# Sample scores made ahead of the prompt's index projections, and single gate matmuls in the sample's attention

## The chip, the cores and the metric

One NeuronCore of a Trainium2 chip runs the whole program in one launch. The metric is device time in microseconds (us), lower is better. Engines are named as in the profile: PE (TensorE), DVE (VectorE), ACT (ScalarE), POOL (GpSimd), SP (SyncE, which here only issues DMAs).

## The reference, cut to what matters

One step of a two-layer decoder for a prompt of 1024 rows and a sample group of 8 x 4 = 32 rows, all float32. The change touches the first mixer of layer 0:

```python
def ab_mixer(h, pos, w_in, w_out, lb, glr_norm_w, s0, attend):
    aq, ak, av, iq, ik, iw, bq, bf, bi, bg = jnp.split(h @ w_in, list(IN_OFFSETS), axis=-1)
    ...
    qi = rope(iq.reshape(B, T, IDX_HEADS, IDX_DIM), pos)
    ki = rope(ik, pos)
    att = attend(q, k, v, qi, ki, iw).reshape(B, T, A_Q)
def index_scores(qi, wi, ki):
    s = jnp.einsum('bthd,bsd->bths', qi, ki) * (IDX_DIM ** -0.5)
    return jnp.einsum('bths,bth->bts', jax.nn.relu(s), wi * (IDX_HEADS ** -0.5))
```

Each query keeps the 256 keys with the highest index score and attends over those. A sample query scores 8192 cached index keys, found through a page table, and 4 new ones; the chosen rows of the key and value caches are gathered. A prompt query scores the prompt's own keys. Beside this runs a gated recurrence with inputs bq, bf, bi, bg; bf goes through f = lb + (1 - lb) sigmoid(bf), key = (1 - lb) sigmoid(-bf).

## The kernel before

The program is a row of stages; within a stage each engine has its own list of instructions, written out by hand, and semaphores order them. No engine enters a stage before all have left the one before. Row tiles have 128 rows: eight for the prompt (`NT`), and a ninth of 32 for the sample. The stages that matter:

- `load_normalised` (line 177) brings x in, normalises each tile and turns it into `hT`; `lower_bound` makes lb.
- `project_rows(["iq", "ik"])`: a job is one chunk of 512 columns (72 for ik with iw) by one tile: eight matmuls over the depth (line 433). ACT copies the result out (line 459), POOL applies rope to iq, ik, aq and ak (lines 502, 508), PE turns the rotated tile, ACT copies that. SP loads each chunk's weights (`w_chunk`, 2 MB, line 386) one chunk ahead, and stores finished tiles. The sample's iq and iw go to DRAM and back.
- `score_sample` (line 1313): the page table comes in as eight small copies (line 1343), DVE makes row numbers (`index`, line 1425), POOL gathers 32 blocks of cached index keys, and for each PE turns it (line 1385) and multiplies (line 1393), DVE applies relu and sums (lines 1449, 1453).
- `select_sample` with `project_rows([av, bi, bg, aq, ak], scores=True)`: two things side by side. DVE takes the best 256 of each quarter of a query's scores (32 rounds from line 1533 on), merges the four lists, and then starts the threshold search for the prompt. PE projects the five chunks, and in the first 24 jobs also makes the prompt's index scores, two steps per job.
- `attend_sample`: POOL gathers the chosen key rows, later the value rows, through a ring of 12 slots. PE turns each of 64 pairs of keys into one bank (line 1893), ACT copies the bank out (line 1834), and after four pairs PE scores them (line 1904). In between PE makes the gate projections of bf and bq, 192 matmuls of 352 columns (line 1920). Then softmax, and 16 value products (line 1915).

The threshold search finds the prompt's 256th score of each row bit by bit: a pass counts, for six tiles, the scores above a candidate (line 637). The sign and bits 30 to `EARLY_BIT` (21) are done at the end of the selection, the bits down to `LATE_BIT` (4) in the attention before the key logits are needed, the last four later, then the masks.

To merge the lists DVE needs them on other partitions. SP moves them; where in SP's list that happens is set by a job number:

```python
    def move_lists(sp):
        sp.wait_ge(found, 1)
        for a in range(4):
            sp.dma_start(cand[:, a, :], best[a * NS:(a + 1) * NS, :]).then_inc(cand_landed, 16)
        sp.wait_ge(counted, 1)
```

`moves={3 * (NT + 1) + 1: move_lists}` is the second job of aq. At the second job of a chunk SP first issues the next chunk's load, and that waits for the chunk before to be projected: `sp.wait_ge(projected, (NT + 1) * (i - 1))`.

Of the kernel before, what the change touches and what calls it, by code (L numbers as in the profile page):

```python
# [12 lines left out]
P = 128  # L13
# [163 lines left out]
def load_normalised(k, ctx, block):  # L177


    io, ps = k.io, k.ps  # L180
    rows = k.sb(ctx, "x_rows", [P, 3, D])
    square = k.sb(ctx, "x_square", [P, D])
    stat = k.sb(ctx, "x_stat", [P, 3, 3])
    landed = k.sem_ring(ctx, "x_landed", 3)
    tables, rooted, scaled, turned, copied = k.sems(ctx, "tables", "rooted", "scaled", "turned", "copied")

    @block.sync
    def _(sp):
        for r in range(NT + 1):
            n = rows_of(r)  # L190
            if r >= 3:
                sp.wait_ge(turned, r - 2)
            src = io["x_prompt"][0, r * P:(r + 1) * P, :] if r < NT else io["x_sample"].rearrange("b t d -> (b t) d")
            sp.dma_start(rows[0:n, r % 3, :], src).then_inc(landed[r % 3], 16)
        table = io["c_rope"].rearrange("t a d -> t (a d)")
        sp.dma_start(k.rope[:, 0:NT, :], table[0:SEQ].rearrange("(r p) n -> p r n", p=P)).then_inc(tables, 16)
        sp.dma_start(k.rope[0:NS, NT, :], table[SEQ:R]).then_inc(tables, 16)
        sp.dma_start(k.part[:], io["c_part"]).then_inc(tables, 16)
        sp.wait_ge(tables, 48)

    @block.scalar
    def _(act):
        for r in range(NT + 1):
            n, s = rows_of(r), r % 3
            act.wait_ge(landed[s], 16 * (r // 3 + 1))
            if r >= 3:
                act.wait_ge(scaled, r - 2)
            act.activation(square[0:n], rows[0:n, s, :], ACT.Square, accum_out=stat[0:n, s, 0:1])
            act.drain()
            act.activation(stat[0:n, s, 1:2], stat[0:n, s, 0:1], ACT.Sqrt, bias=k.eps[0:n, 0:1], scale=1.0 / D).then_inc(rooted, 1)  # L210

    @block.vector
    def _(dve):
        def copy(r):

            n, b = rows_of(r), 2 * (r % 2)
            dve.wait_ge(turned, r + 1)
            src = ps[:, b:b + 2, :].rearrange("p b (d n) -> p (b d) n", n=P)
            dve.tensor_tensor(k.hT[:, :, r * P:r * P + n], src[:, :, 0:n], k.mix_w[0][:, :, None].broadcast_to([P, KD, n]),
                              ALU.mult).then_inc(copied, 1)  # L220

        for r in range(NT + 1):
            n, s = rows_of(r), r % 3
            dve.wait_ge(rooted, r + 1)
            dve.reciprocal(stat[0:n, s, 2:3], stat[0:n, s, 1:2])
            dve.drain()
            dve.tensor_scalar(rows[0:n, s, :], rows[0:n, s, :], stat[0:n, s, 2:3], None, ALU.mult).then_inc(scaled, 1)
            if r:
                copy(r - 1)
        copy(NT)  # L230

    @block.tensor
    def _(pe):
        for r in range(NT + 1):
            n = rows_of(r)
            pe.wait_ge(scaled, r + 1)
            if r >= 2:
                pe.wait_ge(copied, r - 1)
            for d in range(KD):
                at = (d % 4) * P  # L240
                m = pe.transpose(ps[:, 2 * (r % 2) + d // 4, at:at + n], rows[0:n, r % 3, d * P:(d + 1) * P],
                                 k.ident[0:n, 0:n])
            m.then_inc(turned, 1)


# [81 lines left out]
def project_rows(k, ctx, block, chunks, scores=False, moves=None):  # L327
# [7 lines left out]
    jobs = [(c, r) for c in chunks for r in range(NT + 1)]  # L335
# [5 lines left out]
    if scores:  # L341

        index = k.index = PromptScores(k, ctx)
        assert all(c not in rotated for c, _ in jobs[0:len(index.steps) // 2])

    def score_steps(j):
        return range(2 * j, 2 * j + 2) if scores and 2 * j < len(index.steps) else range(0)
# [9 lines left out]
    def dest(c, r):  # L357

        if r == NT:
            return {"ak": io["k_sample"], "av": io["v_sample"], "ik": io["kidx_sample"], "aq": k.scratch["q_s"],  # L360
                    "iq": k.scratch["iq_s"], "bi": k.scratch["bi"][SEQ:R], "bg": k.scratch["bg"][SEQ:R]}[c]
# [10 lines left out]
    projected, taken, roped, turned, copied, iw_stored = k.sems(  # L372
        ctx, "projected", "taken", "roped", "turned", "copied", "iw_stored")
# [6 lines left out]
    def _(sp):  # L380
        def load(i):
            c = chunks[i]
            if i >= 2:

                sp.wait_ge(projected, (NT + 1) * (i - 1))
            sp.dma_start(w[:, i % 2, :, 0:width[c]], w_in[:, :, COL[c]:COL[c] + width[c]]).then_inc(w_landed[i % 2], 16)

        load(0)
        for j, (c, r) in enumerate(jobs):
            i = j // (NT + 1)  # L390
# [13 lines left out]
        if "ik" in chunks:  # L404
            sp.wait_ge(taken, len(jobs))
            sp.dma_start(k.scratch["iw_s"], k.iw[0:NS, NT, :]).then_inc(iw_stored, 16)
            sp.wait_ge(iw_stored, 16)
# [4 lines left out]
    def _(pe):  # L412
        def turn(j):
# [3 lines left out]
            if scores and t == 0:  # L417
                pe.wait_ge(index.rectified, len(index.steps))
# [7 lines left out]
        for j, (c, r) in enumerate(jobs):  # L426
            i, n = j // (NT + 1), rows_of(r)
# [10 lines left out]
            for u in score_steps(j):  # L438
                index.tensor(pe, u)
# [43 lines left out]
    def _(pool):  # L483
        if scores:
            for u in range(len(index.steps)):
                index.pool(pool, u)
        for j, (c, r) in enumerate(jobs):
            if c not in rotated:
                continue
# [118 lines left out]
EARLY_BIT = 21  # L608
LATE_BIT = 4


class BestKeys:
# [22 lines left out]
    def counts(self, dve, op):  # L635
        for n, i in enumerate(self.tiles):
# [23 lines left out]
    def masks(self, dve):  # L660
        k = self.k
        self.counts(dve, ALU.is_gt)
        dve.tensor_scalar(self.count[:], self.count[:], -1.0, float(TOPK), ALU.mult, ALU.add)
        dve.drain()
        for n, i in enumerate(self.tiles):
# [647 lines left out]
def score_sample(k, ctx, block):  # L1313

    io, ps = k.io, k.ps
    N = BD * 4
    E16 = PAGE // 8
    pages = k.sb(ctx, "pages", [P, N], I32)
# [12 lines left out]
    newq = k.sb(ctx, "new_query", [NS, TD])  # L1331
    g_landed = k.sem_ring(ctx, "keys_landed", 4)
    pt_landed, small_landed, placed = k.sems(ctx, "pt_landed", "small_landed", "placed")
# [3 lines left out]
        "new_summed", "new_turned", "new_ready", "sc_turned", "sc_copied", "zeroed", "reduced")  # L1337

    @block.sync
    def _(sp):  # L1340
        src = io["page_table"].rearrange("b (k i) -> i b k", i=16)
# [3 lines left out]
        iq = k.scratch["iq_s"].rearrange("r (h d) -> r h d", h=H)  # L1345
        for a in range(2):
            sp.dma_start(iq2[:, :, a, :], iq).then_inc(small_landed, 16)
        sp.dma_start(wb[:].rearrange("p q h -> p (q h)"),
                     k.scratch["iw_s"].rearrange("(o q) h -> o (q h)", o=1).broadcast_to([P, NS * H])).then_inc(small_landed, 16)
        sp.dma_start(newb[:], io["c_newbias"]).then_inc(small_landed, 16)  # L1350
# [4 lines left out]
        sp.wait_ge(placed, 16)  # L1355

    @block.gpsimd
    def _(pool):
        view = io["cache_kidx"][0].rearrange("g (s e) d -> (g s) (e d)", s=8)
        pool.wait_ge(indexed, 1)  # L1360
        for j in range(N):
# [5 lines left out]

    @block.tensor
    def _(pe):
        pe.wait_ge(small_landed, 64)  # L1370
        for h in range(H):
            m = pe.transpose(ps[:, 7, h * NS:(h + 1) * NS], iq2[:, h].rearrange("p a d -> p (a d)"), k.ident[0:NS, 0:NS])
        m.then_inc(iq_turned, 1)
        pe.wait_ge(blocks_made, 1)
        pe.matmul(ps[0:NS, 6, 0:NS * H].rearrange("p (b q) -> p b q", b=BD), k.ikT[0:DH, SEQ:R],
                  bd[0:DH, :, 0].rearrange("p b t h -> p b (t h)"), start=True, stop=True).then_inc(new_scored, 1)
# [20 lines left out]
        for j in range(N + 1):  # L1397
            if j < N:
                turn(j)
            if j:  # L1400
                multiply(j - 1)
        pe.wait_ge(new_summed, 1)
# [11 lines left out]
    def _(act):  # L1414
        for j in range(N):
# [5 lines left out]

    @block.vector
    def _(dve):
        dve.wait_ge(pt_landed, 128)
        dve.tensor_scalar(index[:], pages[:], 8.0, k.part[:, 0:1], ALU.mult, ALU.add).then_inc(indexed, 1)
        dve.memset(bd[:], 0.0)
        dve.memset(k.found[:, QUARTER:QUARTER + TD], UNSEEN)
        dve.drain()
        dve.memset(newp[0:1, 0:1], 0.0).then_inc(zeroed, 1)
        dve.wait_ge(iq_turned, 1)  # L1430
        for a in range(2):
            rows = slice(a * DH, (a + 1) * DH)
            src = ps[rows, 7, 0:H * NS].rearrange("p (h b t) -> p h b t", h=H, b=BD)
# [220 lines left out]
def attend_sample(k, ctx, block):  # L1654
# [160 lines left out]
    def _(act):  # L1815
# [42 lines left out]
        for j in range(len(pairs)):  # L1858
            copy_keys(j)
            if j >= 2 * KD and j % (2 * KD) == 0:  # L1860
                forget(j // (2 * KD) - 1)
# [990 lines left out]
```

## Time and profile before

| | |
|---|---|
| three runs, us | 3284.7, 3287.24, 3288.15; median 3287.24 |
| profiled execution, us | 3285.84, span 3284.0 |
| busy over the span | PE 2955.7 (90%), DVE 1711.3 (52%), ACT 785.5 (24%), POOL 492.2 (15%) |
| front | to 243.67 us |
| selection | 243.67 to 624.4 us |
| sample's attention | 624.4 to 867.04 us |
| all stages after it | 867.04 to 3284.0 us |

Times in the trace count from the start of the span. PE's share over the whole span says little about the three stages named, each of which has its own order of waits. In a row of the timeline, what stands in brackets is the idle time of that engine before the instruction, and what ended it. A float32 matmul is recorded as two.

### The profile page before, as it was taken

The numbers are of one execution on the slowest core, as the hardware profiler recorded it, in microseconds if no ns is written. First come the engines' busy times: TensorE is split into PE (matmuls) and PEld (weight loads), VectorE is DVE, ScalarE is ACT, GpSimd is POOL, SyncE is SP. The second block draws the span as 40 slices with busy tenths as digits, with TensorE's granted clock in tenths as the row PEclk, the third lists the DMA queues.
The fourth block names the chain that finished last, engine by engine and source line by source line (L and its number), as shares of the span: only waits on it lengthen the run. The fifth ranks groups of instructions, "written<-read, shape, count | busy, mean of one in ns | idle before, by whom it ended". The sixth has DMA issues, their size and how long they took to land. (4 is left out here: it accounts for less than half of the span.)

```text
span 3284.0 us, 41974 instructions
## 1 busy us (share of the span) xinstructions
PE 2955.7 (90%) x17344; PEld 2528.2 (77%) x17344; DVE 1711.3 (52%) x2105; ACT 785.5 (24%) x1121; POOL 492.2 (15%) x490
## 2 busy tenths in 40 slices
PE   6898999889688869999999999993699999999988
PEld 3593444464366749899999999892499999999988
DVE  2059998987476553433433343647633334344454
ACT  2132441142255511311111111320211111111232
POOL 1422335566442221000000000000000000000000
PEclk8899999899899979999999999996799999999999
DMA  2252120356511132111111111111011111111011
GB/s 90 59 155 79 53 80 8 112 166 184 184 34 37 35 105 68 56 52 40 47 45 52 39 52 34 33 33 52 31 40 51 52 40 52 40 52 40 28 51 68
DMA packets 160300, 207.62 MB, mean 63 GB/s; under 512 B 17127, under 2 KB 121231, under 8 KB 160094
## 3 DMA queue, kind: packets, MB, share of 16 engines
q1 hardware_dynamic: 145253, 154.38, 14.6%
q0 software_dynamic: 14848, 50.34, 5.2%
q8 instruction: 156, 2.56, 0.3%
q14 instruction: 43, 0.34, 0.0%
HBM read 182.13 MB, written 22.78 MB: 62 GB/s over the span
## 5 line engine op out<-in xcount | busy, mean ns | idle before, releaser
L1998 PE MATMUL ps<-h_split,w_split 128*128 128x352 f32 x7488 | 1215.5, 324 | 17.6 <-DVE w_split L2468 8.2
L1998 PEld LDWEIGHTS ps<-h_split,w_split 128*128 128x128 f32 x7488 | 1206.2, 189 | 24.5 <-issue 12.2
L1998 PE MATMUL ps<-hidden,w_split 128*128 128x352 f32 x3456 | 566.1, 323 | 0.0
L1998 PEld LDWEIGHTS ps<-hidden,w_split 128*128 128x128 f32 x3456 | 558.0, 188 | 0.0
L433 PE MATMUL ps<-w_chunk,hT 128*128 128x512 f32 (+3 forms) x1008 | 402.0, 553 | 26.7 <-DMA w_chunk<-in_w_in 26.7
L433 PEld LDWEIGHTS ps<-w_chunk,hT 128*128 128x128 f32 (+1 forms) x1008 | 169.9, 183 | 234.4 <-issue 202.8
L2506 DVE TENSOR_TENSOR xT<-xT,ps 128x1056 f32<-128x1056 f32 x176 | 220.5, 1253 | 203.0 <-PE ps L1998 202.8
L2485 DVE TENSOR_TENSOR hT<-hT,ps 128x1056 f32<-128x1056 f32 x44 | 55.0, 1254 | 361.2 <-PE ps L1998 361.2
L2359 ACT CAST w_split<-hT 128x2048 fp32r<-128x2048 f32 (+1 forms) x82 | 145.4, 1773 | 388.1 <-PE ps L1998 388.1
L2468 DVE TENSOR_TENSOR w_split<-hT,w_split 128x2048 fp32r<-128x2048 f32 (+1 forms) x82 | 175.0, 2134 | 80.4 <-ACT w_split L2359 79.2
L2495 DVE TENSOR_TENSOR hT<-hT,ps 128x1056 f32<-128x1056 f32 x44 | 55.2, 1255 | 233.4 <-PE ps L1998 233.4
L2380 ACT ACTIVATE hT<-hT 128x1056 f32<-128x1056 f32 x44 | 47.9, 1088 | 441.7 <-DVE hT L2485 441.6
L2385 ACT CAST hidden<-hT 128x1056 fp32r<-128x1056 f32 x44 | 47.3, 1075 | 421.0 <-DVE hT L2495 421.0
L1920 PE MATMUL ps<-hT,w_gate_tile 128*128 128x352 f32 x384 | 128.4, 470 | 0.0
L637 DVE TENSOR_SCALAR_CACHE_REDUCE score_hits<-xT,threshold 128x384 uint8<-128x384 f32 (+1 forms) x132 | 116.1, 941 | 1.8
L459 ACT ACTIVATE raw<-ps 128x512 f32<-128x512 f32 (+3 forms) x63 | 34.2, 543 | 317.4 <-PE ps L433 317.4
L1920 PEld LDWEIGHTS ps<-hT,w_gate_tile 128*128 128x128 f32 x384 | 68.8, 193 | 40.7 <-issue 14.4
L1998 PE MATMUL ps<-mix_split,w_out_split 128*128 128x352 f32 x576 | 98.8, 330 | 0.0
L502 POOL TENSOR_TENSOR rope_part<-raw,rope 128x512 f32<-128x512 f32 (+3 forms) x72 | 73.9, 1046 | 163.1 <-ACT raw L459 161.9
L1998 PEld LDWEIGHTS ps<-mix_split,w_out_split 128*128 128x128 f32 x576 | 94.2, 193 | 0.1
L1034 DVE COPY_PREDICATED g_att<-g_level,ps 128x512 f32<-128x512 int32 (+1 forms) x67 | 47.9, 714 | 80.2 <-PE ps L878 76.1
L598 POOL TENSOR_TENSOR xT<-xT 128x384 f32<-128x384 f32 (+5 forms) x42 | 70.5, 1679 | 101.7 <-ACT xT L588 99.6
(339 smaller groups left out, 3107.1 us busy)
## 6 DMA issues: line engine op xcount, KB each, us to landing
hT<-in_w_up SPq DMA_DIRECT2D x44, 1024.0 KB, 5.1
hT<-in_w_down SPq DMA_DIRECT2D x22, 1024.0 KB, 4.8
w_chunk<-in_w_in SPq DMA_DIRECT2D x6, 2048.0 KB, 8.4
hT<-in_w_ple_gate SPq DMA_DIRECT2D x16, 512.0 KB, 3.8
x_rows<-in_x_prompt SPq DMA_DIRECT2D x8, 512.0 KB, 4.5
w_gate_tile<-in_w_in SPq DMA_DIRECT2D x8, 512.0 KB, 5.3
w_out_raw<-in_w_out SPq DMA_DIRECT2D x8, 512.0 KB, 4.3
x_rows<-in_x_prompt SPq DMA_DIRECT2D x16, 256.0 KB, 2.6
```

The lines of the kernel that those rows point to most:

```text
L433: m = pe.matmul(ps[0:n, j % 4, 0:width[c]], hT[:, d, r * P:r * P + n], w[:, i % 2, d, 0:width[c]], start=d == 0, stop=d == KD - 1)
L502: pool.tensor_tensor(part[0:n, a, 0:cols].rearrange("p (h t d) -> p h t d", h=heads, t=2), v, table[:, a, :, :][:, None, :, :].broadcast_t ...
L598: pool.tensor_tensor(sc, sc, self.relu[:, u % 2, 0:(i + 1) * P], ALU.add).then_inc(self.summed, 1)
L637: dve.tensor_scalar(self.hit(i), mask_of(self.k, i), self.cand[:, n:n + 1].bitcast(F32), None, op, ALU.add, accum_out=self.count[:, n:n + 1])
L1034: dve.copy_predicated(att[0:n, :, 0:n], level[0:n, lvl, 0:n][:, None, :].broadcast_to([n, BH, n]), src).then_inc(placed, 1)
L1920: m = pe.matmul(ps[:, 4 * (i % 2) + n, 0:GC], w[:, i % 2, d, :], hT[:, d, n * GC:(n + 1) * GC], start=d == 0, stop=d == KD - 1)
L1998: m = pe.matmul(out, w[a], x[b][:, g * GC:(g + 1) * GC], start=first and i == 0, stop=last and i == 2)
L2359: act.copy(ws[:, slot, 0, 0:cols], raw_flat(k, slot, cols)).then_inc(w_high, 1)
L2468: dve.tensor_tensor(ws[:, slot, 1, 0:cols], raw_flat(k, slot, cols), ws[:, slot, 0, 0:cols].bitcast(F32), ALU.subtract).then_inc(w_ready, 1)
L2485: dve.tensor_tensor(grouped(gate[:, i, :]), grouped(rstd), bank_cols(ps, 3 * i), ALU.mult).then_inc(gate_taken, 1)
L2495: dve.tensor_tensor(grouped(exact), grouped(gate[:, i, :]), bank_cols(ps, 3 * i), ALU.mult).then_inc(drained, 1)
L2506: dve.tensor_tensor(x, x, bank_cols(ps, 3 * (d % 2)), ALU.add).then_inc(drained, 1)
```

## The change

1. The stages `load_normalised` and `project_rows(["iq", "ik"])` are gone. `score_sample` now brings in the sample's rows first, projects only their iq and ik, ropes them on POOL between the fourth and the fifth gather, and normalises the prompt's tiles one by one between the key steps (PE turns them at odd steps, DVE scales and copies, ACT takes the square root). The sample's index queries no longer go through DRAM.
2. The chunks iq and ik of the prompt (eight tiles each) come first in the selection's `project_rows`; the prompt's score steps begin at job 18 in place of 0. `move_lists` stays at the second job of aq.
3. `EARLY_BIT` goes from 21 to 9 and `LATE_BIT` from 4 to 0: 23 passes in the selection, 9 in the attention, none later. Four of the six masks are made ahead of the logits.
4. In the attention the gates are issued one at a time from one stream (`gates(n)`), nine ahead of the first keys; the ring has 16 slots in place of 12. The affine steps of f and key move from POOL to ACT, which puts them behind pairs 12, 32 and 52.

```diff
@@ project_rows
-    jobs = [(c, r) for c in chunks for r in range(NT + 1)]
+    jobs = [(c, r) for c in chunks for r in range(NT if c in ("iq", "ik") else NT + 1)]
+    starts = [jobs.index((c, 0)) for c in chunks] + [len(jobs)]
...
+        plain = starts[[c not in rotated for c in chunks].index(True)]
+        first = plain + LAG - 1
...
-                sp.wait_ge(projected, (NT + 1) * (i - 1))
+                sp.wait_ge(projected, starts[i - 1])
...
             for u in score_steps(j):
+                if u == 0:
+                    pe.wait_ge(copied, unplain)
                 index.tensor(pe, u)
...
-EARLY_BIT = 21
-LATE_BIT = 4
+EARLY_BIT = 9
+LATE_BIT = 0
@@ score_sample, SP
+        sp.dma_start(rows[0:NS, 0, :], io["x_sample"].rearrange("b t d -> (b t) d")).then_inc(x_landed[0], 16)
+        sp.dma_start(w_iq, w_in[:, :, COL["iq"]:COL["iq"] + 512]).then_inc(w_landed[0], 16)
+        sp.dma_start(k.part[:], io["c_part"]).then_inc(pt_landed, 16)
         for s in range(8):
             sp.dma_start(pages[s:P:8, :].rearrange("p (b k) -> p b k", b=BD), src,
                          allow_slow_non_contiguous=True).then_inc(pt_landed, 16)
...
@@ score_sample, PE
+        turn_x(0)
+        pe.wait_ge(x_copied, 1)
+        project(0, w_iq, 512)
+        project(1, w_ik, IK_COLS)
+        turn(0)
+        turn_x(1)
+        turn(1)
+        turn_x(2)
...
+        for j in range(2, N + 2):
+            if j > 2 and j % 2 and LEAD + j // 2 - 1 <= NT:
+                turn_x(LEAD + j // 2 - 1)
+            if j < N:
+                turn(j)
+            if j == 2:
+                pe.wait_ge(taken, 2)
+            if j - 2 < N - 1:
+                multiply(j - 2)
@@ select_sample
-    project_rows(k, ctx, block, chunks, scores=True, moves={3 * (NT + 1) + 1: move_lists})
+    project_rows(k, ctx, block, chunks, scores=True, moves={2 * NT + 3 * (NT + 1) + 1: move_lists})
@@ attend_sample, DVE
         best.search(dve, EARLY_BIT - 1, LATE_BIT)
+        best.masks(dve, 0, SOONER)
...
-        best.search(dve, LATE_BIT - 1, 0)
...
-        best.masks(dve)
+        best.masks(dve, SOONER, len(best.tiles))
@@ attend_sample, PE
+        gates(9)
+        for m in range(len(groups)):
+            for quarter in range(QUARTERS):
+                turn_keys(QUARTERS * m + quarter)
+                gates(1)
+                if quarter == 1 and m:
+                    score_keys(m - 1)
+            gates(1)
+        gates(1)
+        score_keys(len(groups) - 1)
...
+        gates(15)
+        pe.wait_ge(scaled, 2)
...
+        gates(6)
+        pe.wait_ge(probs_copied, 2)
+        pe.wait_ge(v_landed, 32)
...
+        for m in range(len(groups)):
+            weigh_values(m)
+            gates(6)
@@ build
-                    k.stage((load_normalised,), (lower_bound,))
-                    k.stage((project_rows, ["iq", "ik"]))
...
-                    k.stage((score_sample,))
-                    k.stage((select_sample, ["av", "bi", "bg", "aq", "ak"]))
+                    k.stage((lower_bound,), (score_sample,))
+                    k.stage((select_sample, ["iq", "ik", "av", "bi", "bg", "aq", "ak"]))
```

SP's list in the selection, around the lists, before (`scratch_bg` are the stores of bg's tiles, `w_chunk` the load of a chunk's weights, here ak's):

```order
L386 DMA w_chunk<-in_w_in 128x8x512
L403 DMA scratch_bg<-raw 128x512 x7
L403 DMA scratch_bg<-raw 32x512
L386 DMA w_chunk<-in_w_in 128x8x512
L1520 DMA cand<-best 32x256 x4
L1523 DMA span_of_part<-span 32x2 x4
```

The same place now:

```order
L323 DMA w_chunk<-in_w_in 128x8x512
L340 DMA scratch_bg<-raw 128x512 x7
L340 DMA scratch_bg<-raw 32x512
L323 DMA w_chunk<-in_w_in 128x8x512
L1613 DMA cand<-best 32x256 x4
L1616 DMA span_of_part<-span 32x2 x4
```

The order around the lists is the one of before; the chunks iq and ik stand ahead of all of it.

PE in the attention, one group of four key pairs before (`gathered`: a turn of four transposes; `w_gate_tile`: gates; `gathered_keysT`: the score of the group):

```order
L1904 MATMUL ps<-gathered_keysT,q_among_zeros 32x128 x16
L1893 MATMUL ps<-ident,gathered 128x128 x4
L1920 MATMUL ps<-hT,w_gate_tile 128x352 x2
L1893 MATMUL ps<-ident,gathered 128x128 x4
L1920 MATMUL ps<-hT,w_gate_tile 128x352 x2
L1893 MATMUL ps<-ident,gathered 128x128 x4
L1920 MATMUL ps<-hT,w_gate_tile 128x352 x2
L1893 MATMUL ps<-ident,gathered 128x128 x4
```

The same now, one group:

```order
L1986 MATMUL ps<-ident,gathered 128x128 x4
L2020 MATMUL ps<-hT,w_gate_tile 128x352
L1986 MATMUL ps<-ident,gathered 128x128 x4
L2020 MATMUL ps<-hT,w_gate_tile 128x352
L1997 MATMUL ps<-gathered_keysT,q_among_zeros 32x128 x16
L1986 MATMUL ps<-ident,gathered 128x128 x4
L2020 MATMUL ps<-hT,w_gate_tile 128x352
L1986 MATMUL ps<-ident,gathered 128x128 x4
L2020 MATMUL ps<-hT,w_gate_tile 128x352 x2
```

A turn has one gate behind it in place of none or two, the score has moved behind the second turn, and a group has five gates in place of six.

SP at the start of the program's second stage, now (`kT` and `qT` are the rooms that hold x and iq's weights for a while):

```order
L1307 DMA kT<-in_x_sample 32x1024
L1308 DMA qT<-in_w_in 128x8x512
L1309 DMA part_const<-in_c_part 128x2
L1311 DMA pages<-in_page_table 16x32x1 x8
L1314 DMA w_ik<-in_w_in 128x8x72
```

The page copies, which stood alone at the start of a stage, stand behind a load of 2 MB.

## Rows read from the trace of the kernel before

**Rows 1.** timeline, PE: the next stage's first matmul (columns: start us, us, engine, line)

```profile
867.04 0.80 PE L824 MATMUL ps<-kT,qT 64*128 64x128 f32 x4 [7.97 <-PEq L124]
```

**Rows 2.** timeline, DVE, start of the selection

```profile
243.67 2.30 DVE L1533 MAX8 best<-found 128x8 f32<-128x2052 f32 x1 [0.87 <-PEq L124]
```

**Rows 3.** timeline, PE, first projection

```profile
47.02 11.42 PE L433 MATMUL ps<-w_chunk,hT 128*128 128x512 f32 x20 [11.44 <-DMA w_chunk<-in_w_in]
```

**Rows 4.** timeline, PE, start of the sample's scores

```profile
146.80 1.06 PE L1372 MATMUL ps<-ident,iq_twice 32*128 32x32 f32 x8 [12.55 <-DMA new_bias<-in_c_newbias]
153.85 1.37 PE L1393 MATMUL ps<-iq_blocks,keysT 128*128 128x64 f32 x8
```

**Rows 5.** timeline, DVE, lists and search passes of the selection

```profile
496.10 0.67 DVE L1562 TENSOR_TENSOR xT<-cand 32x512 f32<-32x512 f32 x1
...
548.63 0.06 DVE L643 MEMSET threshold<- 128x6 f32 x1
...
616.56 0.61 DVE L637 TENSOR_SCALAR_CACHE_REDUCE xT<-xT,threshold 128x384 uint8<-128x384 f32 x1
...
622.41 0.23 DVE L1628 COPY slots<-ps 128x64 f32<-128x64 f32 x1
```

**Rows 6.** timeline, POOL, its last rope

```profile
616.58 1.25 POOL L508 TENSOR_TENSOR rot<-rope_part 32x512 f32<-32x512 f32 x1
```

**Rows 7.** timeline, DVE in the sample's attention

```profile
753.49 0.42 DVE L1780 COPY prob_rows<-ps 128x256 f32<-128x256 f32 x1 [25.56 <-PE ps L1965]
```

**Rows 8.** timeline, SP, first issues of the program's second stage

```profile
6.07 13.32 SPq L194 DMA_DIRECT2D x_rows<-in_x_prompt  x6
```

**Rows 9.** DMA issues (KB each, median us from issue to landing)

```profile
w_chunk<-in_w_in SPq DMA_DIRECT2D x6, 2048.0 KB, 8.4
pages<-in_page_table SPq DMA_DIRECT2D x8, 2.0 KB, 2.6
cand<-best SPq DMA_DIRECT2D x4, 32.0 KB, 7.3
```

**Rows 10.** timeline, SP, the lists

```profile
483.86 2.70 SPq L1520 DMA_DIRECT2D cand<-best  x4
```

**Rows 11.** timeline, ACT, copies of projected tiles

```profile
56.75 0.60 ACT L459 ACTIVATE raw<-ps 128x512 f32<-128x512 f32 x1 [19.72 <-PE ps L433]
...
107.02 0.60 ACT L459 ACTIVATE raw<-ps 128x512 f32<-128x512 f32 x1 [6.23 <-PE ps L433]
...
114.44 0.59 ACT L459 ACTIVATE raw<-ps 32x512 f32<-32x512 f32 x1 [6.35 <-PE ps L433]
...
130.69 0.18 ACT L458 ACTIVATE iw<-ps 128x8 f32<-128x8 f32 x1 [1.39 <-PE ps L433]
```

**Rows 12.** timeline, PE, one group of key pairs

```profile
648.35 0.60 PE L1893 MATMUL ps<-ident,gathered 128*128 128x128 f32 x4
649.62 1.08 PE L1904 MATMUL ps<-gathered_keysT,q_among_zeros 128*32 128x128 f32 x32 [0.68 <-ACT gathered_keysT L1834]
650.63 0.66 PE L1893 MATMUL ps<-ident,gathered 128*128 128x128 f32 x4
...
652.31 0.60 PE L1893 MATMUL ps<-ident,gathered 128*128 128x128 f32 x4
652.75 1.35 PE L1920 MATMUL ps<-hT,w_gate_tile 128*128 128x352 f32 x4
```

**Rows 13.** timeline, PE, from the key logits to the values

```profile
753.39 10.92 PE L1920 MATMUL ps<-hT,w_gate_tile 128*128 128x352 f32 x36
...
772.12 1.07 PE L1915 MATMUL ps<-gathered,q_among_zeros 128*32 128x512 f32 x8
```

**Rows 14.** timeline, PE, beside ACT's first sigmoids

```profile
669.27 0.66 PE L1893 MATMUL ps<-ident,gathered 128*128 128x128 f32 x4 [0.71 <-ACT gathered_keysT L1834]
```

**Rows 15.** timeline, POOL, gathers of values

```profile
773.49 0.95 POOL L1749 DMA_INDIRECT gathered<-in_cache_v,slot_row  x1 [12.71 <-PE ps L1915]
...
848.05 0.95 POOL L1749 DMA_INDIRECT gathered<-in_cache_v,slot_row  x1 [0.30 <-issue]
```

More of the change, by code:

```diff
@@ L172, in load_constants @@
     k.lb_logit = [k.vec[:, 8 * KD + i * BH:8 * KD + (i + 1) * BH] for i in range(2)]
[L177 to L243, printed above, removed]
@@ L343, in project_rows @@
         index = k.index = PromptScores(k, ctx)
-        assert all(c not in rotated for c, _ in jobs[0:len(index.steps) // 2])
+        plain = starts[[c not in rotated for c in chunks].index(True)]
+        first = plain + LAG - 1
+        assert all(c not in rotated for c, _ in jobs[plain:first + len(index.steps) // 2])
     def score_steps(j):
-        return range(2 * j, 2 * j + 2) if scores and 2 * j < len(index.steps) else range(0)
+        at = 2 * (j - first) if scores else 0
+        return range(at, at + 2) if scores and 0 <= at < len(index.steps) else range(0)
     nth_rot, nth_store = {}, {}
@@ L371, in project_rows @@
     stored = k.sem_ring(ctx, "rows_stored", RAW)
-    projected, taken, roped, turned, copied, iw_stored = k.sems(
-        ctx, "projected", "taken", "roped", "turned", "copied", "iw_stored")
+    projected, taken, roped, turned, copied = k.sems(ctx, "projected", "taken", "roped", "turned", "copied")
+    chunk_of = [i for i in range(len(chunks)) for _ in range(starts[i], starts[i + 1])]
+    unplain = sum(starts[0] <= j < plain for j in nth_rot) if scores else 0
     def stores_before(j):
@@ L416, in turn @@
             pe.wait_ge(roped, t + 1)
-            if scores and t == 0:
+            if scores and t == unplain:
                 pe.wait_ge(index.rectified, len(index.steps))
@@ L483, in _ @@
     def _(pool):
-        if scores:
-            for u in range(len(index.steps)):
-                index.pool(pool, u)
         for j, (c, r) in enumerate(jobs):
+            if scores and j == plain:
+                for u in range(len(index.steps)):
+                    index.pool(pool, u)
             if c not in rotated:
@@ L633, in hit, with counts @@
         return self.hits[:, mask_offset(i):mask_offset(i + 1)]
-    def counts(self, dve, op):
-        for n, i in enumerate(self.tiles):
+    def counts(self, dve, op, first=0, last=None):
+        for n, i in list(enumerate(self.tiles))[first:last]:
             dve.tensor_scalar(self.hit(i), mask_of(self.k, i), self.cand[:, n:n + 1].bitcast(F32), None,
@@ L658, in search, with masks @@
             dve.drain()
-    def masks(self, dve):
+    def masks(self, dve, first, last):
         k = self.k
-        self.counts(dve, ALU.is_gt)
-        dve.tensor_scalar(self.count[:], self.count[:], -1.0, float(TOPK), ALU.mult, ALU.add)
+        self.counts(dve, ALU.is_gt, first, last)
+        some = self.count[:, first:last]
+        dve.tensor_scalar(some, some, -1.0, float(TOPK), ALU.mult, ALU.add)
         dve.drain()
-        for n, i in enumerate(self.tiles):
+        for n, i in list(enumerate(self.tiles))[first:last]:
             w, x = (i + 1) * P, mask_of(k, i)
@@ L1359, in _, with gather @@
         view = io["cache_kidx"][0].rearrange("g (s e) d -> (g s) (e d)", s=8)
[L1360 to L1361 removed]
+        def gather(j):
             if j >= 4:
@@ L1368, in _ @@
+        pool.wait_ge(indexed, 1)
+        for j in range(4):
+            gather(j)
+        pool.wait_ge(sample_table, 16)
+        rotate(0)
+        rotate(1)
+        for j in range(4, N):
+            gather(j)
     @block.tensor
     def _(pe):
[L1370 to L1374, printed above, removed]
@@ L1375, in _, with turn_x @@
-        pe.matmul(ps[0:NS, 6, 0:NS * H].rearrange("p (b q) -> p b q", b=BD), k.ikT[0:DH, SEQ:R],
-                  bd[0:DH, :, 0].rearrange("p b t h -> p b (t h)"), start=True, stop=True).then_inc(new_scored, 1)
+        def turn_x(t):
+            r = order[t]
+            n = rows_of(r)
+            pe.wait_ge(x_scaled, t + 1)
+            if t:
+                pe.wait_ge(x_copied, t)
+            if t == LEAD:
+                pe.wait_ge(new_summed, 1)
+            for d in range(KD):
+                m = pe.transpose(ps[:, 6 + d // 4, (d % 4) * P:(d % 4) * P + n], rows[0:n, t % 3, d * P:(d + 1) * P], k.ident[0:n, 0:n])
+            m.then_inc(x_turned, 1)
@@ L1378, in turn, with project @@
+        def project(n, w, cols):
+            pe.wait_ge(w_landed[n], 16)
+            for d in range(KD):
+                m = pe.matmul(ps[0:NS, 2 + n, 0:cols], hT[:, d, SEQ:R], w[:, d, :], start=d == 0, stop=d == KD - 1)
+            m.then_inc(projected, 1)
         def turn(j):
```

285 lines of the change are left out of this document (182 added, 103 removed).

## The prediction

> **What bounds the kernel now.** I read the timeline stage by stage, one engine at a time, because the change touches only the part before the next stage's first matmul at 867.04 [rows 1]; what follows is untouched and moves as one block. Times "+x" are us after DVE's first MAX8 of the selection at 243.67 [rows 2], where the front ends.
>
> In the front one thing runs after the other: projections of iq and ik (first matmul 47.02), then the sample's scores, whose first key product is at 153.85 [rows 3, 4]. In the selection DVE and PE run side by side, and DVE is the longer: it goes from +0 to the end of its last search pass, +378.7 (622.41) [rows 2, 5]. PE's part ends with POOL's last rope at 616.58 + 1.25 = +374.2 [rows 6], so the two are balanced. In the sample's attention it is the other way round: DVE's search is over early and DVE then sits idle for 25.56 us until PE delivers the key logits at 753.49 [rows 7]; PE, and later POOL's gathers of values, set that stage.
>
> **Front.** iq and ik for the prompt's eight tiles leave it; only the sample's rows are projected here. The first weights (2 MB) are issued at about 6.4, after the sample's rows (SP starts at 6.07 [rows 8]), and land 8.4 later [rows 9], at 14.8. The eight page copies are issued behind them, at some 0.68 each (four lists took 2.70 [rows 10]). On their own they take 2.6 to land, while the lists `cand`, issued right behind a 2 MB load, take 7.3 [rows 9]. By the first price the page index is there at about 15.0. The lists land about 1.5 after the load ahead of them; for eight copies I take 2.3 after it, 17.1. The other end is 20.0, twice 2.6 after the load. The Trainium skill, in "DMA: Bandwidth & Descriptors" (Queues, rings and completion order), says that each DMA engine consumes the descriptors of one queue in ring order. By that rule the early end is out and the sum stands 2.1 later than by the pages' own row; the lists' row bears it out.
>
> Then: scale, turn and copy the sample's 32 rows, about 2.6 (19.7); iq's eight matmuls from a cold start, 56.75 - 47.02 = 9.7 [rows 3, 11] (29.4); copy 0.6 (30.0); rope of 512 columns, three POOL operations of 1.25 [rows 6] (33.8), the smaller one of ik 1.5 (35.3). Before, first transpose of the sample's queries to first key product was 7.05 [rows 4], with two key turns in it where one will stand (less 1.4); a copy adds 0.5. First key product at **41.5** instead of 153.85: 112.3 earlier. From there on the loop is as before, with one key turn less (0.9) and six x turns more. A turn is eight transposes, twice the 0.44 of four (652.31 to 652.75 [rows 12]), so +5.3. DVE and ACT do the x tiles' norms under PE's work; if one 1024-wide operation per tile came out from under it, 1.2 by twice the 0.60 of 512 columns [rows 11], that would add 7. Front: -112.3 - 0.9 + 5.3 = **-107.9** (between -111 and -103).
>
> **Selection.** PE gets iq and ik first: 107.02 - 47.02 less 0.1 for the copy's start is 59.9 for iq, 130.69 - 114.44 = 16.2 for ik [rows 3, 11]. The chunk av no longer starts cold: first tile 9.7, later ones (107.02 - 56.75)/7 = 7.2, so 0 to 2.5 come back, of which I take 1.5; the wait for the copied ik adds 0.6. All that PE does after it, to the last rope, moves by **75.2** against MAX8, to +449.4. POOL's score sums move with it and stay ahead of the search.
>
> What this hits is a DMA. DVE needs `cand` at 496.10 (+252.4) [rows 5], after work that has nothing to do with PE. SP issues the lists at 483.86, the fourth three quarters of 2.70 later, and they take 7.3 [rows 9, 10]: landed by about 493.2, only 2.9 early. In SP's order they stand behind all stores of bg and the load of ak, which waits for bg's last projection; that order is kept, and bg's last projection is now 75.2 later. So DVE, which had no wait there, **idles 75.2 - 2.9 = 72.3 us**. Nobody waits for DVE meanwhile; but the search is queued behind the lists. The list work then ends at 548.63 - 243.67 + 72.3 = +377.3 [rows 5].
>
> From there come 23 passes instead of 11. Beside POOL's rope one takes (616.56 - 548.63)/10 = 6.79, without it 622.41 - 616.56 = 5.85 [rows 5]. Rope lasts until +449.4: 10.6 passes; the other 12.4 take 72.5. DVE ends at **+521.8**, against +378.7: **+143.1** (between +134, all passes at 5.85, and +150). PE has been idle for some 70 us by then. The twelve passes moved here stood in the attention's cover of 25.56 and later; taking them away there frees nothing by itself, and the four masks made ahead of the logits lie in the same idle time.
>
> **Attention.** Before, a group of four key pairs is three quarters of turn and two gates (650.63 to 652.31: 1.68, later ones 1.62), one bare turn of 1.27 (648.35 to 649.62, with the 0.68 that PE waits for ACT's copy) and a score of 1.01: about 7.2 [rows 12]. With single gates (0.61 each: 10.92/18, two records to a gate [rows 13]) the turn and one gate are 1.05, shorter than the round trip turn - copy - turn of 1.27, which therefore paces two quarters; one is 0.44 + 0.61 + 1.01 = 2.06, one 0.44 + 1.21 = 1.65. Sum 6.2: -1.0 per group, -16.0 in all. Against it: nine gates ahead of the keys, 5.5, half of which lies in the wait for the first keys (+2.8), and ACT's insertions at three places; the present one cost PE 0.71 [rows 14], three of three pieces each I put at 1.2 more. Logits at 753.4 - 12.0 = 741.4. From there to the first values were 18.7 with 27 gates [rows 13]; 21 make it 15.1: 756.5.
>
> The values are paced by POOL: 0.95 + 0.30 per gather when undisturbed, but (848.05 - 773.49)/51 = 1.46 in the mean [rows 15], 10.8 us lost beside DVE's scans and masks. With 16 slots 47 gathers remain after the first product instead of 51; four of six masks have moved ahead, so I put the loss at 6.2 (0 to 10.8). Last gather: 757.5 + 47 x 1.25 + 6.2 = 822.5. Before, 19.0 followed it (six gates, ACT, SP's stores); the gates are now finished earlier (81 left, 6 per product, 13.5 of 16 products), so only landing, last product and the read-out are left, 8.5. Next stage at 831.0 instead of 867.0: **-36.0** (-28 to -41).
>
> **Sum.** -107.9 + 143.1 - 36.0 = -0.8. The profiled execution took 3285.84 (span 3284.0), 1.4 below the median 3287.24: 3285.0 there, **3286** as a median.
>
> **Rivals.**
> *The lists are not late (faster).* If DVE met no wait at `cand`, the list work would end at +305 as now, 21.3 passes fit beside rope, and DVE would end at +459.6: 62 less, **3225**. For it speaks only that DVE has no wait there now [rows 5]; against it SP's order of issue, which puts the lists behind bg. Chance 0.08.
> *The turn's round trip is longer (slower).* There is one bank for turned keys, as before, but now nothing but one gate covers the copy, and ACT has more to do. If a turn with one gate took as long as with two, 1.62, 32 quarters lose 0.35: +11.2, **3298**; from 1.50 on the result is slower. For it: ACT's extra pieces; against: 1.27 was measured with the same copy [rows 12]. Chance 0.14. The pages at 20.0, or rope slowing all passes, reach the same side: 0.11 together.
> *Terms at their good ends (a little faster).* No loss to the gathers, the pages at 15.0, more passes without rope: 3262 to 3280. Chance 0.24.
>
> **How the numbers follow.** Within 0.2% (6.6 us, about what a measurement of this kernel can tell from no change): the forecast, 0.43. Faster: 0.08 + 0.24 = 0.32. Slower: 0.14 + 0.11 = 0.25. The ends of the three terms, all on one side, give 3269 and 3306; a little is added below for gains of which the trace shows nothing: **3262 to 3306**, which leaves out the first rival and a tail on each side.
>
> **What would show it.** First MAX8 near 136; DVE idle some 72 us before the first merge of `cand`, put down to that DMA, which is issued just after bg's last projection; PE without matmuls for 70 us before the attention; the next stage some 209 us after the selection's last pass (245 before). The forecast is wrong if `cand` lands before DVE arrives (then 3225), if MAX8 begins later than 142, or if the key phase keeps 7 us per group.

## The result, and the profile after

| | before | after |
|---|---|---|
| median, us (4 runs each) | 3285.97 (3283.25 to 3288.15) | 3305.11 (3304.87 to 3310.21) |
| span of the profiled execution | 3284.0 | 3303.0 |
| front, to the first MAX8 | 243.67 | 143.51 |
| selection, from there to the last search pass | 378.74 | 529.07 |
| attention, from there to the next stage | 244.63 | 214.18 |
| all after it | 2416.96 | 2416.24 |

The ratio is 1.0062, 95% interval 1.0045 to 1.0080: slower by 0.6%, where no change was forecast. The wait that the forecast rested on is there, but each of the three terms of its sum was off by five to eight us, all toward slower.

The timeline of DVE after, from the start of the selection to its end:

```profile
143.51 2.30 DVE L1626 MAX8 best<-found 128x8 f32<-128x2052 f32 x1 [1.41 <-PEq L125]
...
472.42 1.57 DVE L1655 TENSOR_TENSOR xT<-cand 32x512 f32<-32x512 f32 x1 [71.11 <-DMA cand<-best]
...
521.88 0.06 DVE L578 MEMSET threshold<- 128x6 f32 x1
...
672.58 0.23 DVE L1721 COPY slots<-ps 128x64 f32<-128x64 f32 x1
```

DVE stands idle for 71.11 us before the first merge of the lists, and a DMA ended it; before there was no wait in that place [rows 5]. SP, at the same place:

```profile
462.41 0.32 SPq L340 DMA_DIRECT2D scratch_bg<-raw  x1
462.78 0.43 SPq L323 DMA_DIRECT2D w_chunk<-in_w_in  x1
463.25 2.68 SPq L1613 DMA_DIRECT2D cand<-best  x4
```

The lists go out behind the last store of bg and the load of ak, 319.7 us after the first MAX8; before it was 240.2 [rows 2, 10]. On PE:

```profile
598.84 0.27 PE L1740 MATMUL ps<-new_count,fold 128*32 128x4 f32 x2
673.37 0.23 PE L1742 MATMUL ps<-ident,new_matrix 32*32 32x32 f32 x1 [74.26 <-DVE new_matrix L1727]
```

PE is through at 599 and waits 74.26 us for DVE. After the lists have landed, the selection's end is set by DVE alone.

What the forecast did not have stands in three places. First, ACT, PE and SP where the prompt's ik is projected:

```profile
222.21 0.43 SPq L323 DMA_DIRECT2D w_chunk<-in_w_in  x1
223.36 1.91 SPq L337 DMA_DIRECT2D out_kidx_prompt<-rot  x2
```

```profile
230.75 0.18 ACT L393 ACTIVATE iw<-ps 128x8 f32<-128x8 f32 x1 [5.74 <-DMA out_kidx_prompt<-rot]
```

```profile
232.52 0.47 PE L355 MATMUL ps<-ident,rot 128*128 128x128 f32 x1 [2.46 <-POOL rot L443]
232.79 3.53 PE L366 MATMUL ps<-w_chunk,hT 128*128 128x72 f32 x16
236.11 0.42 PE L355 MATMUL ps<-ident,rot 128*128 128x128 f32 x1
236.32 7.98 PE L366 MATMUL ps<-w_chunk,hT 128*128 128x512 f32 x16
```

Stores of ik's small tiles, issued behind av's load of 2 MB, are late; ACT may not overwrite the ring of three tiles and waits 5.74, POOL and PE behind it. PE's next matmuls are slower too: 3.53 for sixteen that take 1.90 in the other tiles.

Second, two search passes beside POOL's rope, and the end of the last pass (DVE, then POOL):

```profile
570.64 1.27 DVE L572 TENSOR_SCALAR_CACHE_REDUCE xT<-xT,threshold 128x1024 uint8<-128x1024 f32 x1
571.84 0.08 DVE L572 DVE_READ_ACCUMULATOR xT<-xT,threshold 128x1 f32 x1
572.00 0.63 DVE L590 TENSOR_SCALAR threshold_flip<-count 128x6 int32<-128x6 f32 x1
572.70 1.15 DVE L592 SCALAR_TENSOR_TENSOR threshold<-threshold,threshold_flip 128x6 int32<-128x6 int32 x1
573.94 0.61 DVE L572 TENSOR_SCALAR_CACHE_REDUCE xT<-xT,threshold 128x384 uint8<-128x384 f32 x1
...
580.00 1.15 DVE L592 SCALAR_TENSOR_TENSOR threshold<-threshold,threshold_flip 128x6 int32<-128x6 int32 x1
581.25 0.61 DVE L572 TENSOR_SCALAR_CACHE_REDUCE xT<-xT,threshold 128x384 uint8<-128x384 f32 x1
...
672.09 0.17 DVE L590 TENSOR_SCALAR threshold_flip<-count 128x6 int32<-128x6 f32 x1
672.34 0.17 DVE L592 SCALAR_TENSOR_TENSOR threshold<-threshold,threshold_flip 128x6 int32<-128x6 int32 x1
```

```profile
571.33 2.50 POOL L437 TENSOR_TENSOR rope_part<-raw,rope 128x512 f32<-128x512 f32 x2 [3.40 <-ACT raw L394]
573.97 1.28 POOL L443 TENSOR_TENSOR rot<-rope_part 128x512 f32<-128x512 f32 x1
578.63 2.49 POOL L437 TENSOR_TENSOR rope_part<-raw,rope 128x512 f32<-128x512 f32 x2 [3.39 <-ACT raw L394]
581.27 1.27 POOL L443 TENSOR_TENSOR rot<-rope_part 128x512 f32<-128x512 f32 x1
```

The counts themselves are not slowed. The two small operations at a pass's end take 0.63 and 1.15 in place of 0.17 each (the lengths at 672.09 and 672.34, where POOL is idle), and the second ends where a POOL operation ends, at 573.8 and 581.1. From one pass to the next it is 581.25 - 573.94 = 7.31, which is also POOL's 578.63 - 571.33 = 7.30, PE's time for one tile.

Third, the end of the attention (SP, then PE):

```profile
873.43 0.32 SPq L1821 DMA_DIRECT2D scratch_gq<-iqT  x1
873.79 4.42 SPq L1824 DMA_DIRECT2D scratch_gb<-xT  x4
```

```profile
878.30 1.04 PE L2008 MATMUL ps<-gathered,q_among_zeros 128*32 128x512 f32 x2 [1.72 <-DMA gathered<-in_cache_v,slot_row]
881.18 1.91 PE L2008 MATMUL ps<-gathered,q_among_zeros 128*32 128x512 f32 x2 [1.84 <-DMA gathered<-in_cache_v,slot_row]
883.02 1.97 PE L2073 MATMUL ps<-ident,gathered_keysT 128*128 128x128 f32 x8
886.76 0.80 PE L760 MATMUL ps<-kT,qT 64*128 64x128 f32 x4 [1.77 <-PEq L125]
```

The last gather is issued at 874.24 and used at 881.18, while five stores, some 2.6 MB, go out beside it.

### The profile page after: what moved, and what is told of

Same layout as the page of the kernel before. It is cut to its first block and busy times, and to the rows that moved or that the text cites. A ratio compares the mean times of both kernels' runs of the same rounds, so it can differ in the third digit from the quotient of the medians.

```text
span 3303.0 us, 41927 instructions
## 1 busy us (share of the span) xinstructions
PE 2944.7 (89%) x17340; PEld 2519.4 (76%) x17340; DVE 1720.6 (52%) x2108; ACT 790.0 (24%) x1124; POOL 475.1 (14%) x482
## 5 line engine op out<-in xcount | busy, mean ns | idle before, releaser
L366 PE MATMUL ps<-w_chunk,hT 128*128 128x512 f32 (+2 forms) x976 | 393.5, 558 | 15.7 <-DMA w_chunk<-in_w_in 15.7
L572 DVE TENSOR_SCALAR_CACHE_REDUCE xT<-xT,threshold 128x384 uint8<-128x384 f32 (+1 forms) x138 | 121.4, 942 | 2.2
L394 ACT ACTIVATE raw<-ps 128x512 f32<-128x512 f32 (+2 forms) x61 | 33.5, 549 | 299.0 <-PE ps L366 299.0
L2083 PEld LDWEIGHTS ps<-mix_split,w_out_split 128*128 128x128 f32 x576 | 94.2, 193 | 0.1
L437 POOL TENSOR_TENSOR rope_part<-raw,rope 128x512 f32<-128x512 f32 (+2 forms) x68 | 71.0, 1065 | 138.3 <-ACT raw L394 137.4
```

The costliest lines, as they stand in the source:

```text
L366: m = pe.matmul(ps[0:n, j % 4, 0:width[c]], hT[:, d, r * P:r * P + n], w[:, i % 2, d, 0:width[c]], start=d == 0, stop=d == KD - 1)
L437: pool.tensor_tensor(part[0:n, a, 0:cols].rearrange("p (h t d) -> p h t d", h=heads, t=2), v, table[:, a, :, :][:, None, :, :].broadcast_t ...
L572: dve.tensor_scalar(self.hit(i), mask_of(self.k, i), self.cand[:, n:n + 1].bitcast(F32), None, op, ALU.add, accum_out=self.count[:, n:n + 1])
L2083: m = pe.matmul(out, w[a], x[b][:, g * GC:(g + 1) * GC], start=first and i == 0, stop=last and i == 2)
```

## The experiments

All kernels are the changed kernel with the edit shown; each computes everything. The runs e1 to e4 shared 13 runs of the kernel before, median 3286.69, the runs e5 to e8 nine, median 3286.70. Stage lengths are from the profiled execution of each.

**e1_early_lists**

```diff
+    def move_spans(sp):
         sp.wait_ge(counted, 1)
...
-    project_rows(k, ctx, block, chunks, scores=True, moves={2 * NT + 3 * (NT + 1) + 1: move_lists})
+    project_rows(k, ctx, block, chunks, scores=True, moves={34: move_lists, 39: move_spans})
```

Expected: 

> Changed kernel, with SP moving the lists at job 34 (first of bg) and the spans at job 39, so neither waits for bg's last projection. Theory (the wait for cand costs what it idles): the 71.1 us of DVE's wait go; cand lands before DVE arrives near 401, the list work ends near 453 instead of 521.9. 23 passes then start beside POOL's rope, which the changed trace shows to hold a pass at 7.3 us, so about 20 passes until 597 and 3 more at 5.87: the selection ends near 617 instead of 672.6, the run near 3305 - 56 = 3249. Rival (another wait takes the place: SP held by the lists' semaphores keeps the stores of bi and bg back, and ACT and PE stand): PE's last projection comes later than 597 and the gain is under 30 us.

Measured: 3253.82 us, ratio to before 0.9899 (0.9883 to 0.9916). DVE in e1:

```profile
401.80 0.43 DVE L1653 SCALAR_TENSOR_TENSOR row<-row,offset_u 128x256 f32<-128x256 f32 x1
402.14 0.67 DVE L1657 TENSOR_TENSOR xT<-cand 32x512 f32<-32x512 f32 x1
...
620.34 0.23 DVE L1723 COPY slots<-ps 128x64 f32<-128x64 f32 x1
```

The wait is gone, and the run is 51.3 us shorter than the changed kernel. The selection takes 476.2 in place of 529.1, 52.9 less. Of the 71.1 us that DVE had idled, some 18 did not come back, and most of them went into the list work, which takes 61.35 in place of 49.46 (forecast: done near 453; it was 463.5). Two things are new there. DVE's list work ends before POOL has masked the last of the prompt's scores, and DVE waits 5.60 for it; with late lists that wait was hidden. And the merge now runs beside POOL's score sums, where some operations of 0.41 with two inputs take over 2 us, as in the first of these rows:

```profile
406.63 2.30 DVE L1663 TENSOR_TENSOR xT<-xT 32x256 f32<-32x256 f32 x1
...
463.49 0.06 DVE L578 MEMSET threshold<- 128x6 f32 x1 [5.60 <-POOL xT L538]
```

The 23 passes take 156.9 in place of 150.7: the first five meet little of rope (5.87 to 6.83), the next 14 take 7.06 to 7.48. SP was not held: PE's last work of the selection before DVE's end is at 599.77, in the changed kernel at 598.84. The first theory holds, with a second and smaller wait in part of the place; the lists' place alone turns the change from 0.6% slower to 1% faster. Removing the wait is worth 51, not the 71 that it idles nor the 62 of the forecast's first rival.

**e2_fewer_passes**

```diff
-EARLY_BIT = 9
+EARLY_BIT = 14
```

Expected: 

> Changed kernel with EARLY_BIT 14 in place of 9: 18 search passes in the selection, 14 in the attention; lists as late as in the changed kernel. Theory (the selection ends with DVE, PE long idle, and the attention has room for passes since DVE waited 41.58 us for the logits there): the five passes leave the part without rope, 5 x 5.87 = 29.3 us less, about 3276. Rival (the attention has no room for them, or PE sets the selection's end): under 10 us less.

Measured: 3277.67 us, ratio 0.9973 (0.9964 to 0.9983), 27.4 less than the changed kernel. The selection is 29.1 shorter (499.96), the attention no longer (211.82). So with late lists each of the last passes in the selection costs its full 5.87, and in the attention it costs nothing.

**e3_old_attend**

```diff
-LATE_BIT = 0
+LATE_BIT = 4
...
```

with the function `attend_sample` of before in place of the new one.

Expected: 

> Changed kernel with the attention of before (gates in twos and ones, ring of 12, f and key scaled on POOL, all masks at the end), EARLY_BIT 9 and LATE_BIT 4. The changed kernel's attention takes 214.2 us from the selection's last pass to the next stage, that of before 244.6. Theory: the parts add up, the run is 30 us longer, 3335. Rival (part of the 30 us came from the passes that were moved out of the attention): clearly less than 30, as the old order with only 5 passes ahead of the logits is then shorter than 244.6.

Measured: 3337.20 us, ratio 1.0158 (1.0141 to 1.0175), 32.1 more than the changed kernel. Its attention takes 244.30, with five passes ahead of the logits; before it was 244.63 with 17. The rival is out: the 12 passes moved out of the attention had saved nothing there. The whole gain of that stage is the rest of what this run takes back (gates, ring, scaling, the masks and the last four passes ahead of time), which it does not divide.

**e4_index_later**

```diff
-        dve.wait_ge(pt_landed, 144)
-        dve.tensor_scalar(index[:], pages[:], 8.0, k.part[:, 0:1], ALU.mult, ALU.add).then_inc(indexed, 1)
         scale_x(0)
         copy_x(0)
+        dve.wait_ge(pt_landed, 144)
+        dve.tensor_scalar(index[:], pages[:], 8.0, k.part[:, 0:1], ALU.mult, ALU.add).then_inc(indexed, 1)
```

Expected: 

> Changed kernel with DVE making the page index after the sample rows' scaling and copy, not before. Theory (in the front the pages, landing at 19.1 behind the 2 MB of weights, hold the whole chain because DVE waits for them first): iq's first matmul starts when its weights land, near 15 to 17, instead of 21.9, and the first MAX8 comes 4 to 6 us earlier, 138; the run 3300. Rival (the gathers are the longer chain, or the weights land late because of the pages): first MAX8 within 2 us of 143.5, the run as it was.

Measured: 3304.99 us, ratio 1.0062 (1.0046 to 1.0079), the same as the changed kernel. In its profile iq's matmuls start 5.9 earlier, but the first key turns wait for the keys:

```profile
15.99 9.20 PE L1389 MATMUL ps<-qT,hT 128*32 128x512 f32 x16 [2.63 <-DMA qT<-in_w_in]
25.03 1.16 PE L1389 MATMUL ps<-w_ik,hT 128*32 128x72 f32 x16
27.72 1.09 PE L1399 MATMUL ps<-ident,keys 128*128 128x128 f32 x8 [1.53 <-DMA keys<-in_cache_kidx,index]
```

The first MAX8 is at 140.54, 3.0 earlier. Half the gain is lost to the gathers, which the late pages hold as before. The seven profiles of kernels with the front unchanged have the first MAX8 at 141.74 to 144.25, the two with this edit (e4, e6) at 140.54 and 140.33, so the front does seem to gain some 3 us; the medians, from four runs that lie up to 8 us apart, show none of it.

**e5_early_13**: e1 with

```diff
-EARLY_BIT = 9
+EARLY_BIT = 13
```

Expected: 

> The kernel with early lists (run e1) with EARLY_BIT 13 in place of 9: 19 passes in the selection, 13 in the attention. In e1 the 19th pass ended at 596.9 and PE's last rope at 598.2, so DVE and PE would end together. Theory: the four passes that ran after the rope go, 4 x 5.87 = 23.5, less about 3 that PE's end now sets: 20 less than e1's 3253.8, 3233. Rival (the attention pays the passes back: DVE late for the logits): 3245 or more.

Measured: 3232.43 us, ratio 0.9838 (0.9821 to 0.9854). The selection takes 455.55, the attention 211.78 with 13 passes. As forecast; at the selection's end DVE now waits 3.28 us for PE.

**e6_all**: e5 with the edit of e4 and the two of e8.

Expected: 

> Run e5 with three small changes in the order of issue: DVE makes the page index after the sample's copy (as in e4), SP issues av's load at the first job of ik, not at the second, and SP issues the stores of gb before the last store of gq. Theory (each of these waits stands on the path that sets the end): 3 in the front, 4 in PE's part of the selection, 3 at the attention's end, so 10 less than e5, about 3223. Rival (they were hidden): the same as e5 within 3.

Measured: 3222.96 us, ratio 0.9810 (0.9793 to 0.9826): 9.5 less than e5. By stages 1.4 in the front, 6.0 in the selection, 1.5 in the attention, where 3, 4 and 3 were forecast: the sum came true, the parts did not. This is the best version, 1.9% faster than before.

**e7_rope_halves**: e1 with POOL's rope in halves.

```diff
+            pieces = [slice(0, heads)] if heads == 1 else [slice(0, H // 2), slice(H // 2, H)]
             for a, v in ((0, x), (1, x[:, :, ::-1, :])):
...
+                for p in pieces:
...
+            for p in pieces:
+                at = slice(p.start * DH, p.stop * DH)
+                m = pool.tensor_tensor(rot[0:n, j % RAW, at], part[0:n, 0, at], part[0:n, 1, at], ALU.add)
+            m.then_inc(roped, 1)
```

Expected: 

> The kernel with early lists (run e1), with each of POOL's three rope operations of 512 columns made as two of 256. Theory (beside rope a search pass takes 7.3 us because its last two small operations wait for the end of the POOL operation that runs, so DVE falls in step with PE's period of 7.31): the wait is for half as long an operation, a pass beside rope falls to 6.4 to 6.9 us, and the selection ends 2 to 12 us earlier than e1's 620. Rival (the passes are slowed by something else in that stretch, as the traffic of ak's stores and loads): 7.3 per pass as before, the end as in e1.

Measured: 3238.31 us, ratio 0.9852 (0.9836 to 0.9869), 15.5 less than e1. The end of a pass beside rope in e7:

```profile
578.92 0.48 DVE L594 TENSOR_SCALAR threshold_flip<-count 128x6 int32<-128x6 f32 x1
579.48 0.61 DVE L596 SCALAR_TENSOR_TENSOR threshold<-threshold,threshold_flip 128x6 int32<-128x6 int32 x1
580.18 0.61 DVE L576 TENSOR_SCALAR_CACHE_REDUCE xT<-xT,threshold 128x384 uint8<-128x384 f32 x1
```

The two small operations take 0.48 and 0.61. The passes from 462.08 to 592.67 take 6.22 in the mean (130.59 / 21), and the selection ends 15.3 earlier than in e1. POOL does the same arithmetic in more operations, so it is the length of the single POOL operation that sets the price, not the traffic. The gain is larger than the 12 I gave as its upper end: seven of these 21 passes take 5.87 or 5.88, as if there were no rope, and the mean is under the 6.4 that I gave as the lower end of a pass.

**e8_two_stores**

```diff
-            if r == 1 and i + 1 < len(chunks):
+            if r == (0 if c == "ik" else 1) and i + 1 < len(chunks):
...
-        for i in range(BH):
-            sp.wait_ge(scanned, i + 1)
-            sp.dma_start(k.scratch["gb"][i], f[:, i, :]).then_inc(stored_b, 16)
+                if i == 2 * BH - 2:
+                    for n in range(BH):
+                        sp.wait_ge(scanned, n + 1)
+                        sp.dma_start(k.scratch["gb"][n], f[:, n, :]).then_inc(stored_b, 16)
```

Expected: 

> Changed kernel with two issues of SP moved: av's load at the first job of ik in place of the second, and the stores of gb before the last store of gq. In the changed kernel ACT waited 5.74 us for a store of ik's rows that was issued behind av's 2 MB load, PE stood 2.5 and ran cold after; and the last gathers of values took some 6 us to land beside 2.5 MB of stores of gq and gb. Theory: bg's last projection and with it the lists come 4.3 us earlier against MAX8, and the attention's end 2 to 4; 3305 - 7 = 3298. Rival (both waits are hidden or only move): within 2 of 3305.

Measured: 3297.84 us, ratio 1.0034 (1.0021 to 1.0046), 7.3 less than the changed kernel. DVE, ACT and PE in e8:

```profile
465.50 1.54 DVE L1655 TENSOR_TENSOR xT<-cand 32x512 f32<-32x512 f32 x1 [66.62 <-DMA cand<-best]
```

```profile
223.57 0.18 ACT L393 ACTIVATE iw<-ps 128x8 f32<-128x8 f32 x1 [1.62 <-DMA out_kidx_prompt<-rot]
```

```profile
867.81 3.54 PE L2009 MATMUL ps<-gathered,q_among_zeros 128*32 128x512 f32 x16
871.28 0.66 PE L2074 MATMUL ps<-ident,gathered_keysT 128*128 128x128 f32 x4
```

ACT's wait for the store falls from 5.74 to 1.62, and DVE's wait for the lists by 4.5; the selection is 5.5 shorter. The last value products run through without a wait, and the attention is 5.3 shorter (208.92). Both waits stood on the path. From the issue of the last gather to the next stage it is 7.9 in place of 12.5; in e6 the same edit made it 8.1 from e5's 11.0. That the stages give 10.8 and the medians 7.3 lies within what two profiles of one stage differ by: all that follows the attention took 2416 to 2421 in these runs.

## Why the prediction was wrong

**What held.** The place and the mechanism of the main wait, at the lists, behind bg; e1 shows that it is the order of issue that makes it. That its size came so close, 71.1 for 72.3, is partly luck: the lists came 4.2 later after the first MAX8 than forecast (328.9 for 324.7), and DVE was at the merge 5.4 later than before (257.8 for 252.4), which the forecast had left unchanged. That twelve passes moved into the selection free nothing in the attention (e3), and that DVE then sets the selection's end while PE is idle for 70 us (74.26). In the attention the logits came 119.8 after the last pass (forecast 119.0), a turn with one gate took 1.33 to the 1.27 I had, the first values came 15.2 after the logits (15.1), the last gather 66.7 after those (66.0). The rival of a longer round trip is out.

**What failed** is the sum -107.9 + 143.1 - 36.0, measured as -100.2 + 150.3 - 30.4 = +19.7, with 0.7 less in the rest of the program.

1. *Selection, "beside POOL's rope one takes 6.79".* That was a mean over ten passes of before, and in the first four of them the last operation was not held. Two of these operations before, of the second pass and of the eighth:

```profile
560.32 0.17 DVE L657 SCALAR_TENSOR_TENSOR threshold<-threshold,threshold_flip 128x6 int32<-128x6 int32 x1
...
600.62 1.15 DVE L657 SCALAR_TENSOR_TENSOR threshold<-threshold,threshold_flip 128x6 int32<-128x6 int32 x1
```

In the changed kernel it is held in all ten passes beside rope, and such a pass takes 7.39 (522.07 to 595.95, ten passes). e7 shows the cause. The 23 passes took 150.5, forecast 144.5: +6.0. The range did hold this price, up to +150, but the term was taken from the mean. (Its lower end, all passes at 5.85, comes to +133 by its own numbers, not +134.)
2. *Selection, "PE moves by 75.2".* It was 79.5. I priced the stage of ik from the front, where no load of 2 MB stood ahead of its stores; in the selection av's load does. The cost is PE's wait and slower matmuls, 4.3; e8 takes it away (there the lists are issued 74.1 later than before, against MAX8). That a small transfer behind a large one is late is what I had used for the pages, from the lists' own row; I did not look for the other small transfers that the moved work issues. Of this, 3.0 is made up by the list work, 49.5 in place of 52.5; that it fell better against POOL's operations is likely, but no run took it apart.
3. *Front, "first key product at 41.5".* It was 44.4, and the first MAX8 came at 143.5, past the 142 that the forecast had named as a sign of being wrong. SP needed 9.61 for the eight page copies in place of the 5.4 that 0.68 each make, so the index came at 19.14, not 17.1. SP before, where the copies stood alone, then SP and DVE after:

```profile
136.63 5.41 SPq L1343 DMA_DIRECT2D pages<-in_page_table  x8
```

```profile
7.57 9.61 SPq L1311 DMA_DIRECT2D pages<-in_page_table  x8
```

```profile
19.14 0.24 DVE L1504 TENSOR_SCALAR index<-pages,part_const 128x32 int32<-128x32 int32 x1 [10.48 <-DMA pages<-in_page_table]
```

The issue itself is slower behind the large load; the forecast had priced it as alone. From the end of the issue to the index it is 1.96, as before (142.04 to 144.00), so the forecast's choice between the copies' own row and a landing behind the load was not what decided, and nothing here tests the rule of the rings that it weighed. From the first key product to the first MAX8 it was 99.1, forecast 94.2. PE ran at half clock at the loop's start, after three waits of 1.3 to 1.9 us for DVE:

```profile
20.00:44.00 24.00, 18.40 (x90) 9.75 (x91) 9.13 (x25) 7.50 (x17) 11.40 (x13) 0.92 0.63 222
44.00:50.00 6.00, 6.00 (x30) 6.00 (x29) 2.52 (x5) 2.03 (x4) 0.94 (x1) 0.50 0.76 276
50.00:135.00 85.00, 84.76 (x767) 84.06 (x765) 52.97 (x76) 36.90 (x73) 23.48 (x25) 1.00 0.58 174
```

(Stretches of time on PE: length, busy of PE, PEld, DVE, ACT and POOL, the granted clock as a share of 2.4 GHz, DMA share, GB/s.) Six us at 1.2 GHz in place of 2.4 cost about three, by estimate. That this was the larger part of the 4.9 is argued from these rows; no run took it apart.
4. *Attention, "landing, last product and the read-out, 8.5".* It was 12.5. I had the stores of gq and gb finished earlier with the gates, and did not see that they would then start at the moment of the last gathers. e8 moves gb's and the wait goes.

A forecast of "same" from two terms of over a hundred that cancel needed each to about 5%; errors of 6 to 8 in each, which is what they had, decide the sign.

## What to carry to other kernels

When work is put ahead of a queue's order, list every transfer that stands behind it in that order, the small ones too, and ask which engine needs each and when: here the issue of the lists at a job number of its own was worth 51 us, and two other issues moved were worth 7. Taking a wait away gives back less than it idles, when another wait is hidden behind it. An operation that is slowed by another engine should be priced at its locked rate, not at the mean of a stretch in which it was locked for part of the time. And where passes can be put in either of two stages, put them where an engine other than DVE sets the end: five passes moved gave 27 us (e2).

## What the runs showed of the hardware that was not expected

- DVE's search falls in step with POOL: small DVE operations (0.17 alone) are held beside a running POOL operation, the last of them to its end, so a pass of 5.87 is drawn out to PE's period of 7.31. Halving each POOL operation brought the passes to 6.22 in the mean, at the same work for POOL, and 15.5 us. The Trainium skill, in "SBUF — State Buffer" (Who interferes with whom), says that a DVE instruction with two SBUF inputs contends with a GpSimd instruction that reads SBUF, and that the second to issue is blocked until the first is done. The SCALAR_TENSOR_TENSOR, with two inputs, agrees: 1.15 for 0.17, and its end is at POOL's end. The counts, with one input, were not held. The TENSOR_SCALAR before it, with one input too, was (0.63 for 0.17); no run here shows why.
- SP's issue of small copies slows behind a 2 MB load: eight page copies took 9.61 to issue behind it (9.33 to 9.94 in the other kernels with this front) and 5.41 alone.
- The same small copies can be very differently late: the four lists landed in 1.8 us (median) in e1, and in 7.3 behind ak's load.
